# Filling TensorE's waits, reordering the routing and splitting the release of two weight slots in a decoder layer

**Profile.** How to read it: one execution, slowest core, us unless ns; L and a number is a source line. 1 busy time by engine, 2 the same in 40 slices (tenths; PEclk the granted TensorE clock), 3 DMA queues, 4 the chain that set the end, 5 groups by cost and what they waited for, 6 DMA issues and landing times. The chain is left out here.

```text
span 1118.6 us, 31404 instructions
## 1 busy us (share of the span) xinstructions
PE 947.1 (85%) x13084; PEld 597.1 (53%) x13085; DVE 222.5 (20%) x477; ACT 168.0 (15%) x438; POOL 82.4 (7%) x261
## 2 busy tenths in 40 slices
PE   5999999797969787558787799999799969699975
PEld 5968884554535454324444455565355535355542
DVE  5489433410101010000101011111101101011103
ACT  2334211220101010001101011111011101011102
POOL 0000000010101000000101011001011101011000
PEclk9999999799989898889989899999899989899988
DMA  9997957799999999999999999999999999999995
GB/s 378 427 383 323 429 246 301 298 398 428 429 431 431 432 431 431 431 431 431 431 431 431 431 431 430 430 431 429 427 428 431 431 431 430 431 431 432 434 429 230
DMA packets 24248, 456.64 MB, mean 408 GB/s; under 512 B 2968, under 2 KB 3224, under 8 KB 4512
## 3 DMA queue, kind: packets, MB, share of 16 engines
q1 hardware_dynamic: 24080, 456.28, 95.9%
q10 hardware_dynamic: 144, 0.03, 0.0%
HBM read 455.25 MB, written 1.05 MB: 408 GB/s over the span
## 5 line engine op out<-in xcount | busy, mean ns | idle before, releaser
L1424 PE MATMUL banks<-weight_slots,work_sb 128*32 128x256 f32 x9408 | 574.4, 392 | 71.0 <-DMA weight_slots<-w_mlp 36.9
L1424 PEld LDWEIGHTS banks<-weight_slots,work_sb 128*32 128x32 f32 x9408 | 320.6, 113 | 285.3 <-DMA weight_slots<-w_mlp 43.1
L1087 DVE TENSOR_SCALAR work_sb<-banks 128x256 f32<-128x256 f32 x49 | 20.8, 425 | 651.4 <-PE banks L1424 651.4
L1415 PE MATMUL banks<-b1q,bsel 128*32 128x256 f32 x784 | 70.2, 431 | 72.8 <-DMA weight_slots<-w_mlp 55.1
L554 POOL TENSOR_TENSOR gsel<-sel,gates 128x128 f32<-128x128 f32 x98 | 38.7, 414 | 695.6 <-PE banks L1462 695.4
L736 ACT ACTIVATE work_sb<-work_sb 128x256 f32<-128x256 f32 x49 | 20.4, 417 | 449.8 <-DVE work_sb L1087 449.8
L1415 PEld LDWEIGHTS banks<-b1q,bsel 128*32 128x32 f32 x784 | 25.3, 120 | 101.6 <-DMA weight_slots<-w_mlp 60.0
L1193 PE MATMUL banks<-weight_slots 128*128 128x256 f32 x288 | 64.1, 380 | 0.0
L1193 PEld LDWEIGHTS banks<-weight_slots 128*128 128x128 f32 x288 | 54.2, 190 | 8.9 <-issue 1.9
L1402 PE MATMUL banks<-work_sb,gm 32*128 32x256 f32 x800 | 57.7, 400 | 0.0
L1394 PE MATMUL banks<-h,sel 128*32 128x256 f32 x784 | 56.0, 403 | 0.0
(11 more groups left out here) (215 smaller groups left out, 525.7 us busy)
## 6 DMA issues: line engine op xcount, KB each, us to landing
weight_slots<-w_mlp SPq DMA_DIRECT2D x63, 4096.0 KB, 35.5
weight_slots<-w_mlp SPq DMA_DIRECT2D x66, 2048.0 KB, 37.8
weight_slots<-w_mod_late SPq DMA_DIRECT2D x8, 2048.0 KB, 16.6
weight_slots<-w_mod_early SPq DMA_DIRECT2D x8, 1024.0 KB, 17.1
weight_slots<-w_in SPq DMA_DIRECT2D x2, 4096.0 KB, 25.6
weight_slots<-w_in SPq DMA_DIRECT2D x4, 1024.0 KB, 20.1
weight_slots<-w_br SPq DMA_DIRECT2D x1, 4096.0 KB, 15.8
weight_slots<-w_out SPq DMA_DIRECT2D x1, 4096.0 KB, 16.6
```

The source lines that it names most:

```text
L1087: v.tensor_scalar(gbuf, bank_g, LIMIT, None, ALU.min).then_inc(g_ready, 1)
L1415: mm(bank[part[q], :], bsel[:, bias_row + q // 2, :], b1q[:, (q % 2) * QW:(q % 2 + 1) * QW], start=True, stop=False)
L1424: last = mm(bank[part[q], :], turned[:, at:at + BLK], w[:, k % 4, c:c + QW], start=(begins and k == 0), stop=(k == KT - 1))
```

**Old kernel.**

| what | value |
|---|---|
| median time of 3 runs | 1118.52 us (1118.33 to 1120.84) |
| time of the profiled execution | 1120.32 us |
| its span in the profile | 1118.6 us |
| TensorE matmul busy | 947.1 us (85%) |
| VectorE, ScalarE, GpSimd busy | 222.5, 168.0, 82.4 us |
| moved by DMA | 456.64 MB, mean 408 GB/s |
| mean granted TensorE clock | 0.945 |

**Reference program.**

```python
mod = (silu(c) @ w_mod + b_mod)            # shift, scale, gate, twice
h = rmsnorm(x, g_pre_mix) * (1 + scale1) + shift1
z = h @ w_in + b_in                        # q, k, v, u, v_sg, two gates
merged = sigmoid(g_att) * (attention @ w_br_attn) + sigmoid(g_sg) * (gmlp @ w_br_sg)
y = merged @ w_out + b_out
x = x + gate1 * rmsnorm(y, g_post_mix)
h = rmsnorm(x, g_pre_ffn) * (1 + scale2) + shift2
logits = h @ w_router + b_router           # 32 experts
top_vals, top_idx = top_k(logits, 4);  gates = softmax(top_vals)
# each expert e: 2 projections of 1024 -> 1024 in w1[e], one in w2[e]
hb = xb @ w1[e] + b1[e];  g, lin = min(hb[:, :D], 7), clip(hb[:, D:], -7, 7)
y_e = (g * sigmoid(1.702 * g) * (lin + 1)) @ w2[e] + b2[e]
y = sum over chosen experts of gate * y_e
x = x + gate2 * rmsnorm(y, g_post_ffn)
```

**Change tried.** Seven things are changed; the expert arithmetic and the bytes moved stay the same.

- TensorE issues extra matmuls whose results nobody reads (`keep_busy`), at the start, around the first modulation columns, around the transposes and the router, and ahead of the first block.
- VectorE computes the first block's selection before the gates. The softmax sum now comes from ScalarE's `accum_out` over the four largest logits.
- The gates' transpose goes behind the first gather on TensorE, and into `gm` rather than a buffer of its own.
- The first block count is loaded into TensorE's register ahead of the ranking.
- `w_out` is laid out by halves of its columns, so that half of slot 2 is given away after three of the four `y` groups.
- The last load of slot 5 is split: its upper half waits for `h2_ready` at 4, the lower for the end of the front part as before.
- Inside an expert block the gather goes behind the last `w1` matmuls, and the activations are transposed ahead of the next block's rows and the gates.

```diff
@@ -207,6 +206,7 @@
         padded, replaced = scols(TT, EXPERTS + TOP_K), scols(TT, EXPERTS + TOP_K)
         largest = scols(TT, 2 * TOP_K)
         chosen = scols(TT, EXPERTS)
+        top_exp = scols(TT, TOP_K)
         first_sel = scols(TT, BLK)
         negtop, gsum = scols(TT), scols(TT)
         blocks_f, ends = scols(EXPERTS), scols(MAX_BLOCKS - 1)
...
@@ -403,11 +403,16 @@
 
                 sp.dma_start(slot_rows(s), w1[e, upper]).then_inc(slot_full[s], 16)
 
+            def load_w2_part(e, half, i):
+
+                done = (slot_full[3 * half + 2], w2_rest_full[half])[i]
+                sp.dma_start(slot_rows(3 * half + 2, slice(4 * i, 4 * i + 4)),
+                             w2[e, i]).then_inc(done, 16)
+
             def load_w2(e, half):
 
-                for i, done in enumerate((slot_full[3 * half + 2], w2_rest_full[half])):
-                    sp.dma_start(slot_rows(3 * half + 2, slice(4 * i, 4 * i + 4)),
-                                 w2[e, i]).then_inc(done, 16)
+                for i in range(2):
+                    load_w2_part(e, half, i)
 
             def load_lower_by_pairs(e, value):
...
@@ -440,10 +445,14 @@
             load_w1(0, 1, 1)
             sp.wait_ge(merged_ready, KT)
             load_w1(1, 4, 1)
+            sp.wait_ge(y_full, 2 * TT - 1)
+            load_w2_part(0, 0, 0)
             sp.wait_ge(y_full, 2 * TT)
-            load_w2(0, 0)
+            load_w2_part(0, 0, 1)
+            sp.wait_ge(h2_ready, 2 * TT)
+            load_w2_part(1, 1, 1)
             sp.wait_ge(front_done, 1)
-            load_w2(1, 1)
+            load_w2_part(1, 1, 0)
             sp.wait_ge(order_ready, 2)
             used = sp.alloc_register("blocks_used")
             sp.reg_mov(used, 1)
...
@@ -702,13 +711,12 @@
 
             act.wait_ge(negtop_ready, 1)
             for m in range(TT):
+                s.activation(top_exp[:, m, :], largest[:, m, TOP_K:2 * TOP_K], ACT.Exp,
+                             bias=negtop[:, m:m + 1], accum_out=gsum[:, m:m + 1])
+            for m in range(TT):
                 last = s.activation(gates[:, m, :], padded[:, m, 0:EXPERTS], ACT.Exp,
                                     bias=negtop[:, m:m + 1])
             last.then_inc(gexp_ready, 1)
-            act.wait_ge(gT_full, 1)
-            s.copy(gT.rearrange("p t q -> p (t q)"), banks[:, 0, 0:SEQ]).then_inc(gT_ready, 1)
-
-
             for done in (xg_evac, xgT_ready, sig_ready, actT_ready):
                 act.sem_inc(done, 1)
             blk = act.alloc_register("act_block")
...
@@ -723,7 +731,12 @@
                 act.wait_ge(l_full, read)
                 s.copy(xgT, bank_y).then_inc(xgT_ready, 1)
 
-            gathered(2, 1)
+            act.wait_ge(gather_full, 2)
+            s.copy(xg_rows, bank_x).then_inc(xg_evac, 1)
+            act.wait_ge(gT_full, 1)
+            s.copy(gm[:].rearrange("p t q -> p (t q)"), banks[:, 0, 0:SEQ]).then_inc(gm_ready, 1)
+            act.wait_ge(xturn_full, 2)
+            s.copy(xgT, bank_y).then_inc(xgT_ready, 1)
             act.wait_ge(table_ready, 1)
             def turns(first, end):
                 with act.Fori(first, end) as i:
...
@@ -734,14 +747,17 @@
                         act.wait_ge(g_ready, this)
                         act.wait_ge(act_ready, prev)
                         s.activation(sig, gbuf, ACT.Sigmoid, scale=ALPHA).then_inc(sig_ready, 1)
-                        gathered(act.snap(prev + 2), this)
-
+                        following = act.snap(prev + 2)
+                        act.wait_ge(gather_full, following)
+                        s.copy(xg_rows, bank_x).then_inc(xg_evac, 1)
+                        act.wait_ge(aturn_full, this)
+                        act.wait_ge(res_full, prev)
+                        s.copy(actT, bank_l).then_inc(actT_ready, 1)
+                        act.wait_ge(xturn_full, following)
+                        s.copy(xgT, bank_y).then_inc(xgT_ready, 1)
                         act.wait_ge(gm_full, this)
                         act.wait_ge(combined, this)
                         s.copy(gm[:].rearrange("p t q -> p (t q)"), turned_g).then_inc(gm_ready, 1)
-                        act.wait_ge(aturn_full, this)
-                        act.wait_ge(res_full, prev)
-                        s.copy(actT, bank_l).then_inc(actT_ready, 1)
                         act.wait_ge(res_full, this)
                         act.wait_ge(combined, this)
                         s.copy(y_sb, bank_y).then_inc(res_ready, 1)
...
@@ -1009,26 +1024,26 @@
                             ALU.is_equal).then_inc(chosen_ready, 1)
             dve.wait_ge(chosen_ready, 1)
 
+            link(v.tensor_scalar(posx[:], chosen, -UNROUTED, UNROUTED, ALU.mult, ALU.add))
             v.memset(y_sb, 0.0).then_inc(res_ready, 1)
-            v.memset(gm[:], 0.0).then_inc(gm_ready, 1)
+
+            dve.wait_ge(pos_full, 1)
+            pos_ps = banks[:, 1, SEQ:SEQ + 3 * EXPERTS].rearrange("p (t e) -> p t e", t=3)
+            link(v.tensor_tensor(posx[:], pos_ps[:, 0:TT, :], posx[:], ALU.add))
+            for m in range(TT):
+                v.tensor_scalar(first_sel[:, m, :], slot_iota[:, 0:BLK], posx[:, m, 0:1], None,
+                                ALU.is_equal).then_inc(first_sel_ready, 1)
 
             dve.wait_ge(gexp_ready, 1)
-            link(v.tensor_tensor(gates[:], gates[:], chosen, ALU.mult))
-            link(v.tensor_reduce(gsum, gates[:], AX.X, ALU.add))
             link(v.reciprocal(gsum, gsum))
-            v.tensor_tensor(gates[:], gates[:], gsum.unsqueeze(2).to_broadcast(wide),
-                            ALU.mult).then_inc(gates_ready, 1)
+            for m in range(TT):
+                last = v.scalar_tensor_tensor(out=gates[:, m, :], in0=gates[:, m, :],
+                                              scalar=gsum[:, m:m + 1], in1=chosen[:, m, :],
+                                              op0=ALU.mult, op1=ALU.mult)
+            last.then_inc(gates_ready, 1)
             dve.wait_ge(gates_ready, 1)
             v.tensor_copy(gates_by_quarter, gates[:].unsqueeze(2).to_broadcast(
                 [P, TT, NQ, EXPERTS])).then_inc(gates_ready, 1)
-            link(v.tensor_scalar(posx[:], chosen, -UNROUTED, UNROUTED, ALU.mult, ALU.add))
-
-            dve.wait_ge(pos_full, 1)
-            pos_ps = banks[:, 1, SEQ:SEQ + 3 * EXPERTS].rearrange("p (t e) -> p t e", t=3)
-            link(v.tensor_tensor(posx[:], pos_ps[:, 0:TT, :], posx[:], ALU.add))
-            for m in range(TT):
-                v.tensor_scalar(first_sel[:, m, :], slot_iota[:, 0:BLK], posx[:, m, 0:1], None,
-                                ALU.is_equal).then_inc(first_sel_ready, 1)
 
             over = [P, EXPERTS, MAX_BLOCKS - 1]
             link(v.tensor_tensor(full_blocks, pos_ps[:, 2, :].unsqueeze(2).to_broadcast(over),
...
@@ -1140,7 +1155,13 @@
         def _(pe):
             mm, tr = nc.tensor.matmul, nc.tensor.transpose
 
+            def keep_busy(n, bank, moving):
+
+                for _ in range(n):
+                    mm(banks[:, bank, 0:moving.shape[1]], ident[:], moving, start=True, stop=True)
+
             pe.wait_ge(consts_ready, 1)
+            keep_busy(20, 0, ident[:])
             pe.wait_ge(diag_ready, TT)
             for k in range(KT):
                 for m in range(TT):
@@ -1160,8 +1181,10 @@
                                   start=True, stop=True)
                 last.then_inc(mod_full, 1)
 
+            keep_busy(4, 0, ident[:])
             pe.wait_ge(raw_copied, 1)
             mod_columns(0)
+            keep_busy(8, 0, ident[:])
             w = in_piece(0)[0]
             for k in range(KT):
                 if k % 2 == 0:
...
@@ -1328,7 +1351,11 @@
                 last.then_inc(br_full, 1)
 
             pe.wait_ge(out_in, 16)
-            w = W[:, OUT_SLOT]
+
+            def w_out_half(h):
+                return W[:, OUT_SLOT, 4 * h:4 * h + 4].rearrange("p a n -> p (a n)").rearrange(
+                    "p (k n) -> p k n", k=KT)
+
             pe.wait_ge(late_in, 16 * 3)
             pe.wait_ge(rowb_evac, 3)
             for m in range(TT):
...
@@ -1349,10 +1376,13 @@
             pe.wait_ge(route_in, 16 * 4)
             for m in range(TT):
                 for h in range(2):
+                    if m:
+                        keep_busy(4 if h == 0 else 1, 2, slot_iota[:, 0:SEQ])
                     pe.wait_ge(h2_ready, 2 * m + h + 1)
                     for k in range(4 * h, 4 * h + 4):
                         last = tr(h2T_ps[:, m, k, :], h2[:, m, k * P:(k + 1) * P], ident[:])
                     last.then_inc(h2T_full, 1)
+                keep_busy(2 - m, 2, slot_iota[:, 0:SEQ])
                 for k in range(KT):
                     if k % 4 == 0:
                         i = 2 * m + k // 4
...
@@ -1364,6 +1394,10 @@
                               hT[:, k, m * P:(m + 1) * P], wr[:, k, :], start=(k == 0),
                               stop=(k == KT - 1))
             last.then_inc(logits_full, 1)
```

(87 more changed lines are left out.)

**Estimate beforehand.** From about 225 to 1105 us the weight stream was taken as the bound, DMA full at 430 GB/s. An earlier stream start, 4.5 us, plus 1.0 us at the start gave 5.5 us off 1118.5: 1113.0 us, range 1110.8 to 1115.8.

**After the run.** The kernel needs nearly the same time, 0.41% less.

The changed kernel takes 1114.9 us (median of 6 runs, 1114.46 to 1116.29) against 1120.4 us for the kernel before (median of 6 runs, 1118.33 to 1122.71). The ratio is 0.9959 with a 95% interval of 0.9948 to 0.9970: 4.6 us faster by the ratio, between 3.4 and 5.8 us.

A forecast was written before the change was run, and what follows sets the result against it.

The forecast's parts named there:

- when this stream, at 430 GB/s, begins: Turn 2's first weight transfer, issued at 224.40 us: time taken from the path up to it moves the whole stream.
- the bound for which the prediction gave a chance of 0.87: Whole kernel: faster by over 0.3%, chance 0.87; within 0.3% 0.11, slower 0.02.
- 4.5 us for the path from the output projection to the first block and the issue: First block, begun at 221.29 us, and the issue at 224.40 us should both come some 4.5 us earlier.
- the router and the transposes at full clock: TensorE ahead of the first block: if fillers keep the clock up, these give back about 2.0 us.
- the position matmuls: TensorE ahead of the first block: if fillers keep the clock up, these give back 0.5 us.
- the selection ahead of the gates: VectorE ahead of the first block: computing the selection first brings the gather forward by about another 1 us.
- the gather: First block's 16 gather matmuls on TensorE: 1.93 us at half clock, 1.05 us later; gives 0.9 us.
- the ranking on VectorE: The first block also waits for this chain, which shortens less; no size given.
- The start: First 10 projection matmuls, 3.87 us: a warm clock should nearly halve them; 1 us of it counted.
- The wrong releaser: Turn 2's first transfer, issued at 224.40 us, was said to stand behind the first block's reads.
- The releases by halves: Slots 2 and 5: 2 MB moved to about 194 us, 2 MB ahead of the router; by itself worth nothing.
- The order inside the block: Expert block reordering only releases slots a little earlier; worth nothing where the weight stream binds.

**Why the prediction was right in its direction and wrong in its parts.**

**The main cause.** The kernel is bound by its weight stream, and the change starts the endless part of that stream earlier. The first transfer of the third expert's weights (turn 2) is issued at 219.19 us instead of 224.40, 5.2 us earlier, and from there to the end both profiled executions need the same time, 894.0 and 894.2 us. With 12 more extra matmuls ahead of the ranking matmul and nothing else changed, that issue went back to 223.90 us and the kernel to 1120.03 us, 1.0014 times the kernel before. The prediction said that what counts is when this stream, at 430 GB/s, begins; this run shows it, as long as the queue ahead of the transfer is empty. TensorE comes to that issue earlier because its clock is full (1.00 instead of 0.50 from 210 to 215 us) and because less stands in the way of the gather: neither was enough without the other.

**The size.** Forecast were 5.5 us and 1113.0 us; measured were 1114.9 us and a ratio of 0.9959, that is 4.6 us with 3.4 to 5.8. The median is inside the forecast range of 1110.8 to 1115.8 us. The lower edge of the gain, 0.30%, lies on the bound for which the prediction gave a chance of 0.87, so it was surer than the size of the effect allowed.

**The step that failed: 4.5 us for the path from the output projection to the first block and the issue.** The prediction added about 2.0 us for the router and the transposes at full clock, 0.5 for the position matmuls, 1 for the selection ahead of the gates and 0.9 for the gather. That is 4.4 us. It said that the ranking on VectorE, for which the first block also waits, shortens less, put no number to it and counted 4.5 all the same. The two timelines give, from the transposes behind the output projection on:

| stretch | before | changed | gain | counted |
|---|---|---|---|---|
| up to the second token tile's transposes | 5.65 us | 5.66 us | 0.0 us | 0 |
| these transposes and the router's 16 matmuls | 5.02 us | 3.66 us | 1.4 us | 2.0 us |
| to the end of the position matmuls | 3.00 us | 2.36 us | 0.6 us | 0.5 us |
| to the gather | 1.90 us | 0.74 us | 1.2 us | 1 us |
| the gather | 1.93 us | 1.07 us | 0.9 us | 0.9 us |
| from its end to the ranking matmul | 2.57 us | 3.00 us | -0.4 us | 0 |
| from the ranking matmul to the issue | 3.64 us | 3.74 us | -0.1 us | 0 |

So the issue gains 3.5 us on this path and not 4.5. The router and transposes were priced 0.6 us too high, and the stretch behind the gather, where the gates' transposes and two extra matmuls now stand, was put at nothing and costs 0.4 us. The cap that the prediction left without a number was near: VectorE has the ranking ready at 214.98 us instead of 218.19. Counted from the transposes behind the output projection, that is 1.5 us sooner, and the ranking matmul (215.45 us) could have come at most 0.5 us earlier. Even then the path would have given 4.0 us.

**The start was priced too low, and that hid the error.** The transposes behind the output projection begin at 198.96 us instead of 200.69, 1.7 us earlier, where 1 us was counted; the first ten projection matmuls alone went from 3.87 to 2.32 us. 1.7 + 3.5 = 5.2 us came out near the 5.5 forecast because one term was too small and the other too large. That is luck. The 1.7 us are not sure either: they came in all five profiles with extra matmuls and the new order (198.4 to 199.0 us), but with the extra matmuls added to the kernel before, eight of them ran at half clock, took 3.66 instead of 2.03 us, and only 0.4 us were left at 200 us.

**The prices are not worth their sum one by one.** With the whole change except the extra matmuls, the kernel took 1117.76 us (0.9993, 0.9983 to 1.0003) and the issue came at 224.37 us. With the extra matmuls alone it took 1118.61 us (0.9991, 0.9978 to 1.0004) and the issue came at 223.72 us. Both together give 219.19 us. In the old order TensorE has two pauses just ahead of the gather, 0.93 us of waiting for the gates and 1.16 us of its own semaphore increments, and the granted clock falls to 0.72 behind them (2.4 GHz for a part of the stretch, 1.2 for the rest), so the bias sums take 2.09 us instead of 1.15. In the new order without fillers the clock is at 0.50 from 210 to 220 us and TensorE comes to the ranking matmul 1.5 us after VectorE has the ranking ready (220.44 and 218.97 us), where it is 0.5 us in the changed kernel. In these two kernels the profiled executions were 2.4 and 0.9 us above their medians, so the issues are those of longer executions.

The Trainium skill says of this clock, on the page TensorE: Matmul & The Clock Gate, in the section What's actually happening, that "the default state is throttled, and activity releases the throttle". By that rule the extra matmuls should bring full speed wherever they keep the engine active. The traces agree from 210 to 215 us, with 1.00 in the changed kernel against 0.50 without them; they don't agree at every moment, as TensorE was busy all the time from 17 to 21 us in the kernel before with the extra matmuls, at 0.57.

**The selection ahead of the gates was priced too high.** The prediction gave it about 1 us. With VectorE computing the gates first again and the extra matmuls kept, the issue came 9.99 us behind the position matmuls instead of 9.40, 0.6 us later, and the kernel took 1115.56 us (0.9969, 0.9955 to 0.9983). The gather did come forward by 1.2 us, but for another reason in the main: in the kernel before the selection was ready at 215.38 us, but the gather began only at 216.26, because the wait for the gates and behind it ten semaphore increments, 0.15 us each, stand ahead of it. In the changed kernel it begins 0.05 us after its selection. That is 0.8 us of the 1.2. The move of the increments is part of the change and the prediction doesn't name it; it was not run alone, and neither were the gates' transposes behind the gather and the earlier load of the block count.

**The wrong releaser.** The prediction had turn 2's first transfer wait for the first block's reads. In fact it waits for the table of block counts: 1.77 to 1.78 us from VectorE's cast of the counts to the issue in all eight profiles. The first block begins 5.6 us earlier, the issue 5.2. The numbers are near each other because the table and the block hang on the same ranking matmul, but loading the first block count early, which serves the block, can't move this issue by itself.

**The releases by halves.** The prediction held that they bring nothing by themselves, but that without them the load of the last slot would eat a part of the gain. The second half was found, and more strongly than it said: with both slots loaded whole the issue was still early, at 218.65 us, and the kernel took 1118.36 us (0.9987, 0.9975 to 0.9998). The load of that slot was expected to be drained at about 222 us in the kernel before; its last part was in only at about 225.5 us, but from 223 to 225 us the DMA engines were nearly idle already (0.27 and 0.08 busy), so there it held nothing up. Where both slots were loaded whole the trace shows a stream 0.8 us behind; for the rest of the loss there is no row.

**The order inside the block** was said to be worth nothing in the bound stretch. With the old order there the kernel took 1115.27 us (0.9962, 0.9951 to 0.9974), the same within the intervals. This step held as far as these runs show.

**What stays open.** The kernel before has runs near 1117.7 us and runs from 1120 to 1123 us, and its profiled execution, 1120.32 us, is one of the longer. Why they differ was not tried. It is the reason for comparing issues and streams between profiles, and times by the ratio alone. It also bounds what a single profile can say: two issues 1 us apart in two profiles are no proof that the kernels differ.

**What to carry to other kernels.**

Where the DMA engines are full until the end, look for the one transfer with which the unbroken stream begins, and trace back what releases it; time taken from that chain moves the end one for one, provided that the queue ahead of it is empty by then. A releaser is found by setting several profiles side by side: the distance that stays the same, here 1.77 us from the cast, is the link. A pause marked `<-issue` asks for a look at the instructions between two matmuls; an extra matmul can't fill it from behind. Here the extra matmuls paid only together with an order that left no long pause ahead of the gather. So test such edits together as well as alone, and do not add up their separate estimates. Put a number to a cap before adding up a path beside it.

**What was not expected of the hardware.**

The same extra matmuls at the same place, 16 instructions in the trace, took 2.03 us in one kernel and 3.66 us in another whose program was alike up to there. From 10 to 17 us both had a granted clock of 1.00; from 17 to 21 us it was 1.00 in the first and 0.57 in the second. From 10 us on, what TensorE did before stands in both timelines in the same order and 0.3 us apart.

Ten semaphore increments in a row on TensorE took 1.5 us, 0.15 us each: from 214.66 to 216.16 us in the kernel before, and as long in the kernel before with the extra matmuls.

The last block's time depends on such a dip too. The lines are one group of 64 matmuls of the last block, of the changed kernel and then of the one with the start delayed, with the clock of the latter:

```profile
1089.94 3.66 PE L1449 MATMUL banks<-weight_slots,work_sb 128*32 128x256 f32 x64 [2.74 <-DMA weight_slots<-w_mlp]
```

```profile
1094.60 5.31 PE L1449 MATMUL banks<-weight_slots,work_sb 128*32 128x256 f32 x64 [3.80 <-DMA weight_slots<-w_mlp]
```

```profile
1096.00:1100.00 4.00, 4.00 (x64) 1.99 (x60) 0.43 (x2) 0.42 (x1) 0.00 (x0) 0.75 1.02 434
```

After the wait for the last weights of `w1` the clock was at full speed in the first and partly at half in the second, 1.65 us apart for the same work. Five of the profiles show this group. After waits of 2.31 and 2.74 us it took 3.66 us, after waits of 3.33, 3.60 and 3.80 us it took 5.31 to 5.35 us. The four profiles with such a dip in the last block need 894.3 to 896.2 us from turn 2's issue to the end, the four without it 894.0 to 894.2. Whether the dip makes that difference was not tried.
